# Weight remainders taken last where stages open, and a small softmax in one exponential

## The diff under test

In five stage openings, PE takes for the second slab first only the two products that need its rounded part, interleaved with the three products of the first slab, and the eight chunks of the remainder product after everything else. The first of them now waits for the rounded part alone. DVE writes the second slab's remainder after the last activation chunk, not after the third chunk. In unit C, DVE subtracts the maximum from all scores, ACT runs one exponential over all 8 rows without sums, and DVE sums. DVE normalises unit C before it takes the maxima of unit A0, and one remainder of the mixed output (`mix_lo(l, 1, ...)`) moves from the middle of the units to the end of the last one.

```diff
@@ -435,23 +435,36 @@
 
             slab_begin(pe, i)
             if i.base == FIRSTS[0]:
-                order = [(s, k) for s in range(2) for k in range(KT)]
-            else:
-                order = [(0, 0), (0, 1), (0, 2), (1, 0), (0, 3), (1, 1), (0, 4), (1, 2), (0, 5), (0, 6), (1, 3), (0, 7)]
-                order += [(1, k) for k in range(4, KT)]
-            for s, k in order:
-                j = i + s
+                for s in range(2):
+                    if s:
+                        slab_begin(pe, i + s)
+                    for k in range(KT):
+                        pair_terms(pe, i + s, k, n, (0, 1, 2), ready)
+                return
+            j = i + 1
+            for s, k in [(0, 0), (1, 0), (0, 1), (1, 1), (0, 2), (0, 3), (1, 2), (0, 4), (1, 3), (0, 5), (1, 4), (0, 6), (0, 7),
+                         (1, 5), (1, 6), (1, 7)]:
                 if (s, k) == (1, 0):
-                    slab_begin(pe, j)
-                if s == 0:
-                    pe.wait_ge(on["xm_lo"], ready + k + 1)
-                for c in range(2):
-                    o = (c * KT + k) * P
-                    for g, (w, x) in enumerate(((high(j), xh), (high(j), xl), (low(j), xh))):
-                        m = pe.matmul(PS[:, 2 * j.par + c, 0:n], w[:, o:o + P], x[:, k, 0:n], start=k == 0 and g == 0,
-                                      stop=k == KT - 1 and g == 2)
-                if k == KT - 1:
-                    m.then_inc(slab_used, 1)
+                    pe.wait_ge(hi_done, j.count(4, HI[j.base] + 1))
+                    if j.d >= 2:
+                        pe.wait_ge(drained[j.par], j.count(2, j.d // 2))
+                pair_terms(pe, i + s, k, n, (0, 1) if s else (0, 1, 2), ready)
+            wait_split(pe, j)
+            for k in range(KT):
+                pair_terms(pe, j, k, n, (2,), ready)
+
+        def pair_terms(pe, i, k, n, terms, ready):
+
+            if 0 in terms:
+                pe.wait_ge(on["xm_lo"], ready + k + 1)
+            for c in range(2):
+                o = (c * KT + k) * P
+                for g in terms:
+                    w, x = ((high(i), xh), (high(i), xl), (low(i), xh))[g]
+                    m = pe.matmul(PS[:, 2 * i.par + c, 0:n], w[:, o:o + P], x[:, k, 0:n], start=k == 0 and g == 0,
+                                  stop=k == KT - 1 and g == 2)
+            if k == KT - 1 and 2 in terms:
+                m.then_inc(slab_used, 1)
 
         def token_major(pe, i, ntok, n, xhi, xlo, kts, krow=0):
 
@@ -681,8 +694,6 @@
                 if m < 6:
                     if k:
                         take_rest(k - 1)
-                    if m and k == 2:
-                        split_lo(dve, Idx(FIRSTS[m] + 1), SIZE[FIRSTS[m] + 1])
                 if centre is not None and k + 2 < KT:
                     centre(k + 2)
                 if m < 6 and k == 0:
@@ -692,6 +703,8 @@
                     mm.then_inc(on["v_done"], 1)
             if m < 6:
                 take_rest(KT - 1)
+                if m:
+                    split_lo(dve, Idx(FIRSTS[m] + 1), SIZE[FIRSTS[m] + 1])
 
         def last_pair(eng, i):
 
@@ -1722,6 +1735,9 @@
             def softmax_exp(l, u):
                 act.wait_ge(on["soft_max"], l * UN + u + 1)
                 s = segments(u)
+                if UNITS[u] == "C":
+                    act.activation(s, s, ACT.Exp).then_inc(on["exp_done"], 1)
+                    return
                 for g in range(SEGS[UNITS[u]]):
                     m = act.activation(s[:, g, :], s[:, g, :], ACT.Exp, bias=tiny[:, 8 * (u % 2) + g:8 * (u % 2) + g + 1],
                                        accum_out=tiny[:, 16 + 8 * (u % 2) + g:17 + 8 * (u % 2) + g])
@@ -2152,13 +2168,19 @@
                     ch.after(dve.scalar_tensor_tensor(out=s, in0=src, scalar=HD ** -0.5, in1=bc(bias, SEGS[kind]),
                                                       op0=ALU.mult, op1=ALU.add))
                 ch.after(dve.tensor_reduce(nm, s, AX, ALU.max, negate=True))
-                dve.tensor_scalar(nm, nm, FLOOR, None, ALU.min).then_inc(on["soft_max"], 1)
+                m = dve.tensor_scalar(nm, nm, FLOOR, None, ALU.min)
+                if kind == "C":
+                    ch.after(m)
+                    m = dve.tensor_tensor(s, s, bl(nm, n), ALU.add)
+                m.then_inc(on["soft_max"], 1)
 
             def soft2(l, u):
                 kind = UNITS[u]
                 n, g = KEYS[kind], SEGS[kind]
                 dve.wait_ge(on["exp_done"], l * UN + u + 1)
                 r = tiny[:, 32 + 8 * (u % 2):32 + 8 * (u % 2) + g]
+                if kind == "C":
+                    ch.after(dve.tensor_reduce(tiny[:, 16 + 8 * (u % 2):16 + 8 * (u % 2) + g], segments(u), AX, ALU.add))
                 ch.after(dve.tensor_scalar(r, tiny[:, 16 + 8 * (u % 2):16 + 8 * (u % 2) + g], 1e-30, None, ALU.max))
                 ch.after(dve.reciprocal(r, r))
                 if kind == "C":
@@ -2365,19 +2387,20 @@
                                                  op0=ALU.mult, op1=ALU.mult)
                 m.then_inc(on["pool_out"], 1)
                 soft1(l, 1)
+                soft2(l, 1)
                 dve.wait_ge(on["pool_in"], l + 1)
                 dve.wait_ge(on["conv_done"], l + 1)
                 soft1(l, 2)
                 dve.tensor_tensor(M[:, 4:6, :], M[:, 4:6, :], b1["SG"][:, 4:6, :], ALU.mult).then_inc(on["mix_rest"], 1)
                 for u in range(1, UN):
-                    soft2(l, u)
+                    if u > 1:
+                        soft2(l, u)
                     if u in (3, 4):
                         take_o(l, u - 3)
                     if u + 2 < UN:
                         soft1(l, u + 2)
-                    if u == 3:
+                    if u == 5:
                         mix_lo(l, 1, slice(4, 8), slice(0, T))
-                    if u == 5:
                         mix_lo(l, 2, slice(0, 4), slice(0, P))
                 take_o(l, 2)
                 mix_lo(l, 3, slice(2, 4), slice(P, T))
```

## What the kernel has to compute

```python
def masked_softmax(s, valid):                      # used on 8 rows of 15 compressed keys per query
    s = jnp.where(valid, s.astype(jnp.float32), -jnp.inf)
    m = jnp.max(s, axis=-1, keepdims=True)
    m = jnp.where(jnp.isfinite(m), m, 0.0)
    e = jnp.where(valid, jnp.exp(s - m), 0.0)
    return e / jnp.maximum(jnp.sum(e, axis=-1, keepdims=True), 1e-30)

def post_norm(x, y):
    return layer_norm(ALPHA * x + y)
...
xl = post_norm(xl, 0.5 * g1 * swiglu(modulate(xl, sh1, sc1), ffn1_w_in[l], ffn1_w_out[l]))
...
hl = modulate(xl, sh2, sc2)                        # the next stage's first products need all 8 chunks of it
```

## Baseline

| | before |
|---|---|
| median of 3 runs | 2149.06 us (2146.82 to 2154.97) |
| profiled execution, its own time | 2144.41 us |
| its span | 2142.6 us |
| mean granted TensorE clock | 0.989 |
| PE busy | 2083.0 us (97%) |
| PE weight loads busy | 1776.3 us (83%) |
| DVE busy | 1361.0 us (64%) |
| ACT busy | 753.1 us (35%) |
| POOL busy | 148.1 us (7%) |

### Its profile

The page is one execution under the profiler, slowest core; times in us unless marked ns, Lnnn a source line. Parts: engine busy times, 40 slices in busy tenths (PEclk is TensorE's granted clock), DMA queues, the critical chain, the costliest instruction groups (busy, mean ns, idle before and its releaser), DMA issues. The chain is left out here.

```text
span 2142.6 us, 29244 instructions
## 1 busy us (share of the span) xinstructions
PE 2083.0 (97%) x12224; PEld 1776.3 (83%) x12224; DVE 1361.0 (64%) x2087; ACT 753.1 (35%) x943; POOL 148.1 (7%) x130
## 2 busy tenths in 40 slices
PE   9999999999999999999999999999999999999997
PEld 8979979888888787677888887788888879779997
DVE  6965965776774566646876784655455455566554
ACT  4464465222212443435222212522122242555332
POOL 0500500000002000030000002000000200010001
PEclk9999999999999999999999999999999999999998
DMA  6644644554543200222555543233432333114542
GB/s 234 241 152 139 237 159 175 184 188 170 196 140 125 91 25 6 101 98 107 181 187 182 190 148 125 99 135 111 170 144 100 107 148 138 40 63 149 184 168 88
DMA packets 69228, 301.33 MB, mean 141 GB/s; under 512 B 6128, under 2 KB 24176, under 8 KB 49136
## 3 DMA queue, kind: packets, MB, share of 16 engines
q1 hardware_dynamic: 66384, 290.06, 38.8%
q10 hardware_dynamic: 2720, 9.51, 1.2%
HBM read 298.50 MB, written 1.05 MB: 140 GB/s over the span
## 5 line engine op out<-in xcount | busy, mean ns | idle before, releaser
L413 PE MATMUL PS<-xh,wh 128*128 128x512 f32 (+1 forms) x3772 | 1035.0, 350 | 5.2 <-DVE xl L1067 1.4
L413 PEld LDWEIGHTS PS<-xh,wh 128*128 128x128 f32 x3772 | 681.8, 190 | 98.6 <-issue 2.3
L413 PE MATMUL PS<-xl,wh 128*128 128x512 f32 (+1 forms) x2134 | 728.0, 341 | 0.0
L340 ACT ACTIVATE wh<-raw 128x2048 fp32r<-128x2048 f32 (+3 forms) x225 | 384.7, 1711 | 318.5 <-PE PS L413 230.6
L344 DVE TENSOR_TENSOR wh<-raw,wh 128x2048 fp32r<-128x2048 f32 (+3 forms) x187 | 386.5, 2067 | 144.0 <-ACT wh L340 143.5
L413 PEld LDWEIGHTS PS<-xl,wh 128*128 128x128 f32 x2134 | 405.4, 190 | 45.4
L413 PE MATMUL PS<-HH,wh 128*128 128x512 f32 (+1 forms) x1408 | 396.8, 367 | 0.1
L413 PEld LDWEIGHTS PS<-HH,wh 128*128 128x128 f32 x1408 | 252.8, 188 | 48.9 <-DVE wh L344 0.8
L899 DVE CUSTOM_DVE_ANT_0 NRM<-SQ,CBR 128x1024 f32<-128x1024 f32 x240 | 283.9, 1221 | 6.1 <-DVE mod L899 0.5
L413 PE MATMUL PS<-HL,wh 128*128 128x512 f32 (+1 forms) x704 | 258.2, 367 | 0.0
L834 ACT ACTIVATE SI<-PS 128x512 f32<-128x512 f32 (+1 forms) x88 | 48.0, 546 | 596.2 <-PE PS L413 572.6
(11 more groups left out here) (367 smaller groups left out, 1971.0 us busy)
## 6 DMA issues: line engine op xcount, KB each, us to landing
raw<-ffi_dram SPq DMA_DIRECT2D x88, 1024.0 KB, 5.0
SQ<-adat_dram SPq DMA_DIRECT2D x120, 512.0 KB, 3.7
raw<-ffo_dram SPq DMA_DIRECT2D x64, 704.0 KB, 4.2
raw<-layer_dram SPq DMA_DIRECT2D x36, 1024.0 KB, 5.0
lent<-layer_dram SPq DMA_DIRECT2D x14, 1024.0 KB, 7.4
raw<-odd_dram SPq DMA_DIRECT2D x12, 1024.0 KB, 4.8
raw<-even_dram SPq DMA_DIRECT2D x9, 1024.0 KB, 4.8
raw<-eout_dram SPq DMA_DIRECT2D x4, 1024.0 KB, 4.9
```

The costliest lines, as they stand in the source:

```text
L340: act.activation(high(i)[:, 0:n], raw[:, i.slot, 0:n], ACT.Copy).then_inc(hi_done, 1)
L413: m = pe.matmul(out, w[rows, o:o + P], x, start=n == 0 and j == 0, stop=n == len(tiles) - 1 and j == 2)
```

## On the chip

Run time went down by 1.3%.

The changed kernel takes 2117.43 us (median of 4 runs, 2115.3 to 2120.7) against 2148.76 us (4 runs, 2146.82 to 2154.97). The ratio is 0.9874 with a 95% interval of 0.9845 to 0.9903, or 27 us of 2149 (21 to 33). The two medians lie 31 us apart, since the runs of the kernel before differ by 8 us; against its 25 later runs (median 2146.18 us) the changed kernel is 29 us faster.

What follows compares the result with a forecast made beforehand. The prediction took TensorE as the bound, busy for 97% of the span. Its terms, 11.5 (waits) + 2 (slow clock) + 4 (units) = 17.5 us, less some lost to other waits, gave 2133 us, range 2126 to 2142.

Steps and rivals of the forecast that it cites:

- VectorE's 2.29 us operation makes the long wait, and moving it behind the last chunk removes it: Stage openings: the second slab's remainder, written after the third chunk, makes TensorE wait 2.35 us; moved, all five waits go.
- The remainder comes early enough for its products: Stage openings: remainder ready about 2.3 us after the last chunk, while TensorE still has more filling; no new wait.
- The term for the waits, 5 x 2.3 = 11.5 us: Five changed stage openings: the long wait of 2.3 us goes in each, 11.5 us in all.
- The term for the slow clock, 2 us: After the openings' long wait: two matmuls take 1.05 instead of 0.62 us; 1 to 2 us at some openings, 2 us in all.
- The term for the units, 4 us: Softmax units: the 1.22 us remainder ahead of W1's normalisation leaves the chain; 2 us for each of two layers.
- ScalarE's saving would be mostly lost: Unit C: one operation replaces eight exponentials, a 2.3 us chain; VectorE's two small operations and A0's later maxima lose much again.
- Some of it will meet other waits: Whole kernel: part of the summed 17.5 us is lost to other waits, so the forecast is 2133 us.

## Review

### Why the prediction was right about the direction and wrong about the size

The main cause of the gain is that TensorE no longer stands idle when a stage opens. With the openings changed alone the kernel took 2126.26 us against 2146.18 us, 20 us of the whole gain of 27 us. TensorE's wait for the activations' remainders (the rounding errors that are multiplied as a second part) went from 15.9 to 3.0 us, and with the idle time went the stretches of slow clock that had followed it. The change of the softmax units alone gave 8 us (5 to 11).

**VectorE's 2.29 us operation makes the long wait, and moving it behind the last chunk removes it: right.** The wait of 2.35 us ahead of the third chunk is gone in all five openings. Both halves are needed. With TensorE's new order alone the wait was still 1.04 us and the gain 7.5 us; with VectorE's new order alone TensorE stood 9.6 us at the second slab and the kernel was 48 us slower.

**The remainder comes early enough for its products: right.** In the second opening it is written at 711.9 us, and TensorE asks for it at 715.3 us.

**The term for the waits, 5 x 2.3 = 11.5 us: too small.** It counted the five long waits only, and took each at the idle time that the profile shows. With the openings changed alone and the clock's cost taken off, the kernel is 15.4 us shorter (2118.8 to 2103.4 us). The long waits are 11.6 us of it. Three waits of 0.2 us ahead of the second chunk went too, and the waits ahead of the first chunk changed by 0.7 us or less. The rest is in the stops themselves: a matmul is recorded with 0.39 us where the next one of a stream starts after 0.23 us, so a stop is 0.16 us longer than the idle time shown, and behind it the next matmul follows after 0.34 us, 0.11 us late. With eight stops gone this makes 2.2 us; the last 1 us is within the scatter of the runs. The opening that had no slow clock behind its wait shows it by itself: its pair went from 25.2 to 22.0 us, 3.2 us, with 2.5 us of idle time.

**The term for the slow clock, 2 us: the step that failed most.** I had seen that after the idle time two matmuls took 1.05 instead of 0.62 us and took it to follow at some openings only, 2 us in all, which is about one stretch of 1.7 us. In the trace of the kernel before, five openings hold six stretches at 1.2 GHz instead of 2.4, of 1.7 us cost each. Three (at 708, 1353 and 1732 us) begin right behind the long wait, and three (at 1339, 1718 and 1930 us) ahead of the pair of slabs, in the row sums of the normalisation. In the trace after, the first kind is gone and there are again three of the second (at 691, 953 and 1906 us), so 5.1 us went with the long waits; what starts the other kind stays open. Over all runs the clock (one minus the mean granted clock, times the span) cost 25.1 us before and 18.0 us after, 7 us less and not 2; with the openings changed alone, in 4 runs, it was 20.7 us, 4 us less. That idle time causes it is shown by an experiment that changes little else: five dummy matmuls inside the long wait of the old kernel made it 4.7 us faster, although no useful product started noticeably earlier, and the clock's cost fell from 23.6 to 18.2 us. Nine of them, too many for the wait, lowered it from 25.1 to 17.8 us, and the useful work that they delayed cost as much. The place in the program alone is thereby excluded as the cause. Which of the openings falls into the slow clock differs between executions: in the trace of the kernel before, the second, fourth and fifth had a slow stretch behind the long wait, and in the trace of the kernel with the units changed alone, whose openings are the same, the third and fifth. So a single trace tells the cost badly.

The Trainium skill's page "TensorE: Matmul & The Clock Gate", section "Terms", reckons the penalty of slow time as about that time multiplied by one minus the granted share. The trace agrees where TensorE is busy: 4 us at a mean of 0.57 make 1.7 us, and 12 matmuls of 0.23 us fit into them in place of the 19 at full clock, which is 1.6 us. Its section "A second HAM failure mode: psum-queue depth-cycling" tells of another kernel in which frequent short idle times between groups of matmuls make the clock swing between its two levels. The runs here agree with that: the idle times in question were 2.35 us and less.

**The term for the units, 4 us: a little small.** The traces show 5.2 us, 2.6 us in each layer. That ScalarE's saving would be mostly lost was right: the exponentials of the following unit A0 start at 125.47 us in place of 125.45. By the trace the gain comes from unit C's transposes, 1.24 us earlier, and from the moved 1.22 us remainder, which had held up the normalisation of the fifth unit, W1; W1's transposes start 2.4 us earlier. No run separates the two. The runs of the units alone put their gain somewhat higher, at 8 us (5 to 11), of which 6.6 us are left at full clock.

**"Some of it will meet other waits", a deduction of 1.5 us: did not happen.** The parts added up: the openings alone had a ratio of 0.9904 and the units alone 0.9964, which multiply to 0.9869, and the whole change has 0.9874. TensorE is busy for 97% of the span and goes on without a gap behind each opening, so what was won there was kept.

So in place of 11.5 + 2 + 4 - 1.5 = 16 us, the runs show about 15 us of openings at full clock, 4 to 7 us of clock and 5 to 7 us of units. Together that is the measured gain of 27 us (21 to 33).

### What to carry to other kernels

Price an idle gap of TensorE at its length plus the slow stretch that may follow. Read the length from the starts of the matmuls on both sides, since the idle time shown was 0.3 us short of it here, and the slow stretch from the granted clock over many runs, not from one trace. Where a product is made of three terms with one late operand, put that operand's term last and the terms that lack it in the gap, but only together with the move on the producing engine: of the halves alone, one gave 7.5 of the 20 us and the other a loss of 48 us. Dummy matmuls of the right length in a gap that can't be removed are a cheap way to measure what the gap costs in clock, and to win it back: five of them gave 4.7 us here, while nine overshot and gave nothing clear.

### What the runs showed of the hardware that was not expected

An idle gap of 2.35 us, with two shorter ones of 0.78 and 0.22 us ahead of it, was enough to be followed by half clock; with the long gap filled and the short ones left, the 4 us behind it ran at 1.00 instead of 0.57. Where VectorE's order alone was changed, TensorE waited 34 us more at the openings (45.0 and 4.9 us in place of 15.9), and the kernel became 48 us slower. By the granted clock, slow time went up by 27 us (50.4 in place of 23.6 us), but in stops of 9.6 us the clock fell while TensorE was still idle, and about 12 us of the 27 cost nothing there. The slow stretches do not follow each gap: of four wide openings with the same gap of 2.34 or 2.35 us in the trace of the kernel before, three had one behind it and the one at 976 us had none. A dummy matmul of 256 float32 columns was recorded as two and took 0.41 us (3.69 us for nine), where I had reckoned 0.23 us.
